# A fifth buffer for the up results of the ConvFFN in a two-layer decoder trunk

## What was changed

The number of `agv` buffers gets a name, NAG, and is 5 in place of 4. All four engine programs take the buffer of an up by its number modulo NAG, and ScalarE's wait becomes one for the product of up n-5. The new buffer takes 4096 bytes of each partition, and every buffer that is laid out after it moves up by as much. No instruction is added, removed or moved on any engine; one semaphore wait, of the fifth up, is no longer there, and the others of that kind wait for an earlier count.

```diff
 NWD = 4
+NAG = 5
@@
-    agv = [buf(f"agv{i}", [2, T], F32) for i in range(4)]
+    agv = [buf(f"agv{i}", [2, T], F32) for i in range(NAG)]
@@ scalar_program, up
-                acc = agv[n_up % 4]
-                if n_up >= 4:
-                    act.wait_ge(actb_full, n_up - 3)
+                acc = agv[n_up % NAG]
+                if n_up >= NAG:
+                    act.wait_ge(actb_full, n_up - NAG + 1)
@@ scalar_program, gelu
-                    ag = agv[nth[up] % 4][:, 0, :]
+                    ag = agv[nth[up] % NAG][:, 0, :]
@@ gpsimd_program, up
-                    acc = agv[nth[u] % 4]
+                    acc = agv[nth[u] % NAG]
@@ gpsimd_program, gelu
-                    acc = agv[nth[up] % 4]
+                    acc = agv[nth[up] % NAG]
```

## What the kernel has to compute

```python
def conv_ffn(hn, w_up, conv_w, conv_b, w_down):
    up = causal_depthwise_conv(hn @ w_up, conv_w, conv_b)   # width 3
    gate, val = jnp.split(up, 2, axis=-1)                   # 3072 each
    return (jax.nn.gelu(gate) * val) @ w_down
```

```python
h = h + recurrent_block(rms_norm(h, a_norm), ...)   # gate x RG-LRU scan
h = h + conv_ffn(rms_norm(h, f_norm[0]), ...)
k_sh, v_sh = shared_kv(h, ...)
h = h + swa_layer(rms_norm(h, b_norm), k_sh, v_sh, ...)   # window 128, 16 heads
h = h + conv_ffn(rms_norm(h, f_norm[1]), ...)
```

## Where the time went without the edit

| | |
|---|---|
| three runs, median | 3284.09 us (3280.87 to 3739.11) |
| profiled execution | 3285.81 us |
| its span, slowest core (core 2) | 3284.1 us |
| spans of the 8 cores | 3256.4 to 3284.1 us |
| mean granted TensorE clock, core 2 | 0.973 |
| TensorE matmuls busy | 92% |
| DVE, ScalarE, GpSimd busy | 63%, 59%, 50% |
| DMA, mean rate | 173 GB/s |

### Profiler output for the unedited kernel

The page is one execution under the profiler, slowest core; times in us unless marked ns, Lnnn a source line. Parts: engine busy times, 40 slices in busy tenths (PEclk is TensorE's granted clock), DMA queues, the critical chain, the costliest instruction groups (busy, mean ns, idle before and its releaser), DMA issues.

```text
span 3284.1 us, 55976 instructions; the slowest of 8 cores (3256.4 to 3284.1 us)
## 1 busy us (share of the span) xinstructions
PE 3024.2 (92%) x14299; PEld 1346.5 (41%) x14584; DVE 2063.3 (63%) x2868; ACT 1931.7 (59%) x3920; POOL 1656.3 (50%) x1823
## 2 busy tenths in 40 slices
PE   5498989978999999999999999999999999999999
PEld 1143334433444444444444444444444444444444
DVE  4487375662875857566585875747387684747564
ACT  3456366654672746666584674767666383767643
POOL 3849655575362554535264372535436174544532
PEclk9699999988999999999999999999999999999999
DMA  8489864897455444444445444444445445334434
GB/s 255 155 283 303 287 193 137 267 311 262 152 160 186 148 145 134 133 132 158 155 167 172 151 150 140 131 132 156 143 154 179 157 142 159 129 120 139 154 123 161
DMA packets 192243, 567.68 MB, mean 173 GB/s; under 512 B 22464, under 2 KB 32576, under 8 KB 185792
## 3 DMA queue, kind: packets, MB, share of 16 engines
q1 hardware_dynamic: 182720, 530.54, 50.6%
q10 hardware_dynamic: 9216, 33.56, 2.9%
HBM read 494.15 MB, written 69.86 MB: 172 GB/s over the span
## 4 chain that ended last, share of the span: by engine, by line
PE 61%; DVE 14%; issue 9%; DMA 6%; ACT 5%; POOL 5%; SPq 0%; DVEq 0%; ACTq 0%; POOLq 0%; another core or an unknown queue 0%
PE psum L734 28%; PE psum L749 17%; DVE acc L1096 4%; PE psum L699 4%; PE psum L718 3%; DVE agv L1139 3%; PE psum L759 3%; DVE fxn L1066 2%; PE psum L707 2%; DVE lxn L1064 1%; PE psum L826 1%; ACT L835 1%; PE psum L810 1%; ACT ra L945 1%; DMA w_up_b<-wup 1%
## 5 line engine op out<-in xcount | busy, mean ns | idle before, releaser
L734 PE MATMUL psum<-fxn,wup 128*128 128x512 bf16 x6029 | 1397.1, 385 | 89.1 <-DVE agv L1143 33.3
L734 PEld LDWEIGHTS psum<-fxn,wup 128*128 128x128 bf16 x6144 | 603.2, 99 | 854.4 <-issue 211.1
L966 ACT ACTIVATE agv<-psum,ffnc 128x512 f32<-128x512 f32 x768 | 588.7, 783 | 416.3 <-PE psum L734 336.6
L749 PE MATMUL psum<-actb,wd 128*128 128x512 bf16 x2995 | 675.1, 380 | 10.6 <-POOL wd L1226 2.4
L1139 DVE SCALAR_TENSOR_TENSOR agv<-psum,ffnc,agv 128x511 f32<-128x511 f32 x768 | 570.7, 743 | 152.3 <-ACT tails_f L970 137.9
L1143 DVE SCALAR_TENSOR_TENSOR agv<-psum,ffnc,agv 128x510 f32<-128x510 f32 x768 | 574.8, 748 | 81.9 <-DVE agv L1139 2.7
L1323 POOL TENSOR_TENSOR actb<-agv 128x512 bf16<-128x512 f32 x384 | 503.5, 1326 | 128.3 <-ACT agv L981 80.2
L749 PEld LDWEIGHTS psum<-actb,wd 128*128 128x128 bf16 x3072 | 294.9, 98 | 367.9 <-issue 26.6
L1058 DVE TENSOR_TENSOR h<-psum,h 128x512 f32<-128x512 f32 x256 | 173.6, 688 | 424.8 <-PE psum L749 283.3
L1309 POOL TENSOR_TENSOR agv<-agv,hal 128x4 f32<-128x4 f32 x288 | 67.7, 235 | 724.7 <-DVE agv L1139 708.9
L981 ACT ACTIVATE agv<-agv 128x512 f32<-128x512 f32 x384 | 229.6, 627 | 33.8 <-POOL agv L1309 29.7
(11 more groups left out here) (113 smaller groups left out, 3455.4 us busy)
## 6 DMA issues: line engine op xcount, KB each, us to landing
wup<-w_up_b SPq DMA_DIRECT2D x336, 512.0 KB, 3.7
wd<-w_down_b SPq DMA_DIRECT2D x224, 384.0 KB, 3.5
stage<-w_up SPq DMA_DIRECT2D x48, 1024.0 KB, 9.6
w_up_b<-wup SPq DMA_DIRECT2D x48, 512.0 KB, 10.7
stage<-w_down SPq DMA_DIRECT2D x32, 768.0 KB, 9.6
lw<-w_in_b SPq DMA_DIRECT2D x77, 256.0 KB, 3.3
lw<-w_gate_b SPq DMA_DIRECT2D x77, 256.0 KB, 4.2
lw<-w_out_b SPq DMA_DIRECT2D x56, 352.0 KB, 6.6
```

Source lines behind the costliest of these rows:

```text
L734: i = pe.matmul(bk, w[:, k, g, :], f_xn[:, k, :], start=k == 0, stop=k == KD - 1)
L749: i = pe.matmul(ps[b], wd_s[n % NWD][:, k % (NPAIR // 2), :], actb[:, k, :], start=k == 0, stop=k == NPAIR - 1)
L966: act.activation(out=acc[:, g, :], in_=ps[b], func=AF.Identity, bias=ffnc[:, l, ch, 3:4], scale=ffnc[:, l, ch, 2:3]).then_inc(facc_full)
```

## A guess before measuring

TensorE was taken as the bound, its matmuls filling 92% of the 3284.1 us span. Gaps of 10.9 us less 2.2 us for weights gave 8.7 us off the 3284.09 us median: 3275.4 us, range 3267 to 3288.

## Timing with the edit

New time over old: 0.9972, so close to no change.

The changed kernel took 3272.26 us (median of 20 runs) against 3283.99 us for the kernel before in the same comparison; the ratio is 0.9972, with a 95% interval of 0.9963 to 0.998. That is 9 us less (0.28% of 3284), between 7 and 12 by the interval; the forecast was 8.7. As a time, 3275.4 us was forecast with a range of 3267 to 3288, and 3272.26 lies in it. In some executions the cores of one die run at a lower granted clock for most of the time and take 2% to 14% longer: the two medians above are over all 20 runs, and so lie 11.7 us apart, while every ratio and interval here, and each median in the experiments, leaves such executions out.

The account below looks back on a forecast made before the run.

Parts of the forecast that it names:

- The two gaps of an A slot: Slots with query heads beside up steps: TensorE's idle 0.67 and 1.10 us (once 1.38) go in six slots, 10.9 us.
- R slots at nothing: Slots with the recurrent part beside up steps: removing ScalarE's waits, 4.51 us before up 9, gains nothing.
- the cover is the scan: Before up 9: DVE's scan runs until 2656.39, its tap starts at 2656.40, so ScalarE's 4.51 us earlier doesn't help DVE.
- What is hidden by the x loads: In two of the six A slots the wait for up weights grows by 1.10 us each: 2.2 us off the gain.
- Its mechanism: Weights asked for when up 16 is done land no earlier; the wait grows by 1.10 us, to about 2.6 us.
- something else covers the gaps: Rival: DVE is late or the wait moves to up 14 and up 17; time 3284 us, chance 0.20.
- R slots pay: Rival: ScalarE reaches the recurrent part sooner, gaining up to all 33.3 us, time 3250.8 us; chance 0.06.
- the clock is granted less often: Rival: a denser TensorE is throttled more; four more dips give 3286.6 us; chance 0.08.
- One dip: TensorE at granted clock 0.91 in a 30 us stretch issued 125 matmuls against 138, costing 2.8 us.
- Place of the buffers: Vector operands lie 4 KB per partition further on, costed at nothing.

Follow-up runs that it names:

- the pair with the strict wait: Changed kernel with the old wait (up n-4) kept only in R slots, or only in A slots: ratios to the kernel before 0.9966 and 1.0002.
- the strict wait in R: Changed kernel, but slots with the recurrent part (R) wait for product n-4 as before, A slots for n-5: ratio to the kernel before 0.9966.
- norm late: Changed kernel with the norm of query head 8 at step 11 in place of 10 in A slots: ratio to the kernel before 0.9946.
- short scan: DVE's scan over 64 of 512 columns: kernel before 3259.3 us (ratio 0.9943), changed kernel 3251.28 us (ratio 0.9917).
- the place alone: Kernel before with five agv buffers laid out but four used, so later buffers move by 4096 bytes: ratio to the kernel before 1.000.

## Review

### Why the prediction was right, and where it was off

- **The two gaps of an A slot.** The idle time was sized at 10.9 us; the profile gives 10.8, and the pair with the strict wait puts all of it into A slots. That each gap has a wait for the product upstream, and that DVE is in time without it, held. What the sum left out is the overlap that each gap breaks, 0.17 us of it: up to 12 x 0.17 = 2.0 us, so the gaps were worth up to 12.8 us rather than 10.9. (The third of the six slots gained only 1.8 us in the changed kernel, and 2.1 with the strict wait in R; why was not traced.)
- **R slots at nothing** held, for a wider reason than I gave. I wrote that the cover is the scan and, were it gone, that TensorE would lose up to what its idle time shows. With the scan cut the loss was still nothing, 32.2 - 21.4 = 10.8 us between the two kernels as before. A second cover stands behind it: TensorE's own work for the recurrent part ahead of the up step that needs the bank.
- **What is hidden by the x loads.** I took off 2.2 us a core, since the weights would land no earlier. Over the eight cores the waits from 1040 us on rose from 3.2 us in all (two cores only) to 11.3, which is 1.0 us a core. But the other kernels whose A slots wait for up n-5 and load x at step 16 lost more: from 1040 us on they wait 3.0 us a core (strict in R), 2.8 (norm late) and 2.5 (short scan), against 0.2 to 0.4 in those with up n-4. So the wait grew by 1.0 us in one profile and by 2.1 to 2.6 in three others, and the 2.2 was about right in size.
- **Its mechanism**, that the weights land no earlier and the wait grows by the gap, did not hold. Core 2 went from 1.50 + 0.82 = 2.3 us to 1.90 + 1.05 = 2.95, and neither wait came to the 2.6 that I named. In the slot with 1.05 the weights landed 1.03 us sooner. In the one with 1.90 they landed only 0.20 us sooner, and there a dip of the clock hid the rest. And on core 1 the kernel strict in R waits 5.0 us where the kernel before waited nothing, more than its two gaps of 1.10 us with their overlap could add (2.5 us), so there the weights landed later. That the size came out near is luck; what sets the landing was not tried.
- **The sum against the time.** With up to 12.8 us for the gaps, less 1.0 to 2.6 for the weights, one expects 10 to 12 us. That lies in the interval of 7 to 12, above its middle. That 8.7 came out so near the 9 of the ratio is in part luck: the overlap was left out, and an interval some 6 us wide can't tell 8.7 from 11. The spans of the eight cores in the two profiles differ by 9.6 us in the mean, but the single cores by anything from 23 us shorter to 9 us longer, with the clock's dips in other places, so the spans decide no more than the ratio does.
- **Rivals.** That something else covers the gaps is out by the timeline. That R slots pay is out by the pair. That the clock is granted less often: core means are 0.973 to 0.982 after and 0.972 to 0.981 before, no sign of it. One dip did cost what was estimated: core 2 before, with the dip of the earlier trace rows, took 2683.18 - 2480.46 = 202.72 us for the stretch that takes 200.02 on core 0, 2.7 us more (2.8 was worked out).
- **Place of the buffers**, costed at nothing: held, by the waits and slot lengths with the place alone.

### What to carry to other kernels

A wait that a ring of buffers makes is worth only what the bounding engine idles downstream of it: here 70 us of waiting held 10.8 us of gain, and the 41 us of it in R slots held none. Find the gaps of the bounding engine first and follow each one up to its cause; a kernel that keeps the old wait in one stage alone then gives the share of each stage more sharply than the timings here could. Where the gaps are small, compare the length of a whole stage before and after too: it gave 2.1 us where the idle times gave 1.77, and hardly differed between cores. When units are grouped (three GELUs, then three products), as here, count the ring against the group: four buffers for groups of three made the step behind the group wait, five did not.

### What the runs showed of the hardware

I had not expected that a scan over an eighth of the columns (64 of 512) would still take about half the time: 1.01 us against 1.95 us at up 9, and 0.88 and 0.80 us in the mean of the two kernels against 1.78 and 1.83. Around up 9 GpSimd works beside it; how much of it is a fixed cost was not measured apart.

```profile
L1125 DVE TENSOR_TENSOR_SCAN tu<-ra,state,tu 128x64 f32<-128x64 f32 x66 | 57.8, 876 | 0.1
```
